# Hybrid decoder step with 32 experts: when the weights of experts 1 to 3 are issued

### What does this kernel compute?

```python
x = x + jnp.concatenate([y_a, y_b], axis=-1) @ w_out
x = x + _moe(_rmsnorm(x, norm_ffn), rg_w, rg_b, re_w, re_b, w_gate, w_up, w_down)
...
def _moe(h, rg_w, rg_b, re_w, re_b, w_gate, w_up, w_down):
    """Hierarchical routing per token: top-1 group, then top-2 experts within it."""
    ...
    for e in range(N_EXPERTS):
        he = jax.nn.silu(h2 @ w_gate[e]) * (h2 @ w_up[e])
        out = out + combine[:, e:e + 1] * (he @ w_down[e])
```

### Which lines change?

The semaphores of the four gathers are made earlier, so that the sync engine can wait on them. After the last projection matmul it issues the weights of expert 0 alone, waits until the gathers of experts 0 and 1 have landed, and then issues the weights of experts 1 to 3. Which bytes are moved stays as it was.

```diff
@@ route_parts
     b.w_landed = [s(f"expert_w{k}") for k in range(4)]
+    b.gathered = s.pair("e_gathered", 4)
     b.slots = expert_slots(m, b)
@@ route_parts, sync
         sp.wait_ge(prod, T)
-        for e in range(4):
+        load_expert(sp, b, io, 0, 0)
+        for k in range(2):
+            sp.wait_ge(b.gathered[k], 16)
+        for e in range(1, 4):
             load_expert(sp, b, io, e, e)
@@ expert_stage
-    gathered = s.pair("e_gathered", 4)
+    gathered = b.gathered
```

### What does the profiler show before the change?

How to read it: one execution, slowest core, us unless ns; L and a number is a source line. 1 busy time by engine, 2 the same in 40 slices (tenths; PEclk the granted TensorE clock), 3 DMA queues, 4 the chain that set the end, 5 groups by cost and what they waited for, 6 DMA issues and landing times.

```text
span 1152.5 us, 16712 instructions
## 1 busy us (share of the span) xinstructions
PE 1016.2 (88%) x6640; PEld 912.3 (79%) x6640; DVE 483.1 (42%) x894; ACT 375.8 (33%) x761; POOL 89.3 (8%) x115
## 2 busy tenths in 40 slices
PE   5789999989999999943999976999999999999920
PEld 4678999989999999943788845888888888888810
DVE  5445777795545454404666663111111111111138
ACT  5476776423253534201322221112121111111124
POOL 2000000000000000020000012112121212121100
PEclk9889999999999999956899986999999999999975
DMA  6113667326664562186122148488888878898447
GB/s 215 26 37 114 151 152 180 104 93 203 154 171 127 145 167 54 52 297 198 56 73 74 59 167 351 186 324 324 320 304 316 313 299 324 306 339 308 152 172 298
DMA packets 117804, 221.99 MB, mean 193 GB/s; under 512 B 68460, under 2 KB 81830, under 8 KB 108910
## 3 DMA queue, kind: packets, MB, share of 16 engines
q1 hardware_dynamic: 106726, 199.57, 51.5%
q0 software_dynamic: 9792, 17.19, 3.9%
q10 hardware_dynamic: 1224, 4.39, 1.0%
HBM read 192.33 MB, written 47.26 MB: 208 GB/s over the span
## 4 chain that ended last, share of the span: by engine, by line
PE 46%; DVE 3%; DMA 2%; issue 1%; ACT 0%; SPq 0%; ACTq 0%; POOL 0%; POOLq 0%; DVEq 0%
PE psum L1894 21%; PE psum L1919 10%; PE psum L1779 9%; PE psum L1876 3%; PE psum L1735 1%; DMA xg<-h_rows,slot_rows 1%; DVE x L2191 1%; DVE y L2183 1%; DVE x L2189 1%; DMA y<-expert_rows 1%; PE psum L1727 1%; PE psum L1752 0%; PE psum L1795 0%; DMA wft<-norm_ffn_t 0%; DMA expert_rows<-out,slot_rows 0%
## 5 line engine op out<-in xcount | busy, mean ns | idle before, releaser
L1090 PE MATMUL psum<-hh,wh 128*128 128x350 f32 x672 | 226.3, 337 | 9.3 <-DVE hl L803 5.4
L1090 PE MATMUL psum<-hh,wl 128*128 128x350 f32 x672 | 220.6, 328 | 0.0
L1090 PE MATMUL psum<-hl,wh 128*128 128x350 f32 x672 | 219.9, 327 | 0.0
L1090 PEld LDWEIGHTS psum<-hh,wh 128*128 128x128 f32 x672 | 130.1, 194 | 11.6 <-issue 7.6
L1090 PEld LDWEIGHTS psum<-hl,wh 128*128 128x128 f32 x672 | 129.7, 193 | 1.0 <-issue 0.3
L1090 PEld LDWEIGHTS psum<-hh,wl 128*128 128x128 f32 x672 | 129.4, 193 | 0.0
L1894 PE MATMUL psum<-xgt,wg 128*128 128x128 f32 x1088 | 129.0, 278 | 0.0
L1894 PE MATMUL psum<-xgt,wu 128*128 128x128 f32 x1088 | 127.0, 275 | 0.0
L1894 PEld LDWEIGHTS psum<-xgt,wg 128*128 128x128 f32 x1088 | 126.4, 195 | 0.5 <-issue 0.5
L1906 DVE SCALAR_TENSOR_TENSOR ge<-thx,psum 128x256 f32<-128x256 f32 x34 | 14.3, 421 | 264.4 <-ACT thx L1900 264.4
L1894 PEld LDWEIGHTS psum<-xgt,wu 128*128 128x128 f32 x1088 | 124.2, 192 | 0.0
(11 more groups left out here) (315 smaller groups left out, 1375.9 us busy)
## 6 DMA issues: line engine op xcount, KB each, us to landing
wg<-w_gate SPq DMA_DIRECT2D x34, 1024.0 KB, 4.9
wu<-w_up SPq DMA_DIRECT2D x34, 1024.0 KB, 8.0
wd<-w_down SPq DMA_DIRECT2D x34, 1024.0 KB, 11.8
wst<-w_in SPq DMA_DIRECT2D x28, 512.0 KB, 4.1
y<-expert_rows SPq DMA_DIRECT2D x16, 512.0 KB, 11.4
ck<-qkv_rows SPq DMA_DIRECT2D x9, 702.0 KB
qkv_rows<-acc SPq DMA_DIRECT2D x12, 520.0 KB, 6.0
xb<-x SPq DMA_DIRECT2D x8, 512.0 KB, 4.5
```

Of the source, the lines that this page charges most:

```text
L1090: ins = mm(ps[:, c, 0:ZC], w[:, kk, :], a[:, kk, c * ZC:(c + 1) * ZC], start=(kk == 0 and q == 0), stop=(kk == KD - 1 and q == 2))
```

### How long did it take before?

| what | us |
|---|---|
| median of 3 runs | 1156.56 |
| lowest and highest | 1156.11, 1156.86 |
| the profiled execution | 1154.18 |
| its span | 1152.5 |
| TensorE matmul busy in the span | 1016.2 (88%) |
| VectorE busy | 483.1 (42%) |
| DMA, mean rate over the span | 193 GB/s |

### What was expected?

The prediction took TensorE to starve for the first gathers, then to be the limit to the last expert. With 5.3 us from the first gather and 0.2 from the second turn, 1156.6 - 5.5 = 1151.1 us, range 1149.0 to 1153.8.

### Faster or slower?

Run time stayed within half a per cent, down by 0.46%.

The changed kernel took 1151.08 us (median of 5, 1150.73 to 1151.65) against 1156.81 us (5 runs, 1156.11 to 1157.97). The ratio is 0.9954, 95% interval 0.9941 to 0.9966: faster by 0.46%. The profiled execution took 1151.65 us with a span of 1149.9 us.

A forecast was written before the change was run, and what follows sets the result against it.

The forecast's parts named there:

- The main cause: At the first experts TensorE starves for gathered rows, DMA share 1.02; with less weight traffic it starts at 696.6, not 701.9.
- Ahead of the gathered rows: In the DMA engines at 690 to 700 us: 12.6 MB of weights stand before the gathered rows; the change leaves 3.1 MB.
- The rival of a gather that is slow by itself: First gather: slow by row-by-row fetch, not the queue; TensorE still starts near 702, time 1156.5 us; within 0.2% had 0.10.
- The gather's own time: First gather, four sharing the engines: 3.3 us instead of 8.6, from a nearly quiet indirect transfer's 2.58 us.
- Nothing is given back: Expert 1's weights, issued near 698, land near 708, before matmuls want them at about 716; experts 2 and 3 follow.
- The clock: TensorE's clock as experts start, at half (0.50): its rise moves with the work; some 3 us shift is worth 1.5 us either way.
- The gain stays: From the first experts to the last expert TensorE is the limit, so the 5.5 us gained are kept.
- The sum: Whole kernel: 5.3 us at TensorE's start and perhaps 0.2 at the second turn; 1156.6 - 5.5 = 1151.1 us.

### Why was the prediction right, and which of its steps missed?

In what follows a turn is the transposes of one expert's gathered rows, gate_up its products with the gate and up weights, and down the product behind them. The extra table is made by 36 matmuls of 48 columns (4.1 us), which run between gate_up of expert 0 and the turn ahead of gate_up of expert 1. There are two profiles of the kernel before and two of the changed one.

**The main cause, right.** The first experts start sooner because the gathers of their rows no longer share the DMA engines with the 9.4 MB of weights of experts 1 to 3. The first gather took 8.6 and 8.7 us from issue to landing in the two profiles of the kernel before and 4.3 us in both of the changed kernel; the second took 10.67 and 10.65 us, and 5.0 and 5.1. The gain follows the traffic. Counted from the first gather's issue, gate_up of expert 0 starts and the last scatter of an expert's rows is issued at:

| weights of experts 1 to 3 | gate_up 0 | last scatter | measured ratio |
|---|---|---|---|
| all at the end of the projection (before) | 14.07, 14.04 | 411.75, 411.79 | 1 |
| issued right behind the second gather's issue | 12.30 | 409.30 | 0.9984 (0.9972 to 0.9996) |
| expert 1 early, 2 and 3 behind the landing | 11.04 | 408.44 | 0.9970 (0.9961 to 0.9980) |
| all behind the landing (the change) | 9.33, 9.30 | 407.68, 407.46 | 0.9954 and 0.9963 |

**"Ahead of the gathered rows", too narrow.** The prediction saw the gather stuck behind the 12.6 MB that were issued before it. It shares with them rather than queues behind them. In the kernel before, the last tensor of expert 2 was issued 9.5 us before the first gather and landed at 710.2, some 8 us after it:

```profile
L1821 SPq DMA_DIRECT2D wd<-w_down x1: 452/452/452, 683.8 to 683.8; - x1
...
DMA to landing us min/median/max: 26.4/26.4/26.4
```

And with the weights issued 1.1 us behind the second gather, that gather took 8.91 us instead of 5.0.

**The rival of a gather that is slow by itself, false.** The prediction's strongest way to no gain was that fetching row by row takes 8.6 us whatever else moves. With the engines nearly quiet it took 4.3.

**The gather's own time, too small.** The prediction put 3.3 us, derived from a scatter's 2.58 us, and so 5.3 us gained at the first turn. It was 4.3 us, and 4.25 us gained. The distance from there to gate_up shrank by 0.5 us, not 0.2, since the second turn now waits only for ScalarE's copies.

**"Nothing is given back", wrong in its working.** Expert 1's weights were forecast to land near 708, from 7.4 us at 424 GB/s and 2 us latency after an issue near 698, and to be wanted at 716. They were issued from 700.84 on (the second gather lands at 700.8). Their last tensor was issued at 701.68 and took 14.1 us:

```profile
L1825 SPq DMA_DIRECT2D wd<-w_down x1: 433/433/433, 701.7 to 701.7; - x1
...
DMA to landing us min/median/max: 14.1/14.1/14.1
```

It landed at 715.8, next to three gathers and the next experts' weights in the same engines. TensorE wanted it at 717.28: a margin of 1.5 us, not 8. So in the changed kernel the weights did give nothing back, but narrowly. When the extra table was moved behind gate_up of expert 1, so that its 4.1 us no longer lay in between, TensorE did wait 2.12 us for these weights and the kernel took 1154.72 us. So the change works here because an independent piece of TensorE work covers the late load.

**The clock, bounded but not foreseen.** The prediction let the clock's rise move by a worth of 1.5 us either way. It rose sooner after the first turn, which gave 0.95 us between gate_up of expert 0 and the extra table. Then it fell again to half for some 3 us, in both profiles of the changed kernel and in neither of before, and the stretch from the extra table to down of expert 0 took 13.67 us instead of 12.05 (from 711.73 and 716.45 to 725.40 and 728.50): 1.62 us back.

**"The gain stays", right.** The prediction had TensorE as the limit from there to the last expert. The gain was 4.07 us at down of expert 0 and 4.07 us at the last scatter.

**The sum.** 4.25 + 0.49 + 0.95 - 1.62 = 4.07 us by the first profile of each kernel, 4.33 by the second (411.79 - 407.46), against 5.5 forecast. The medians differ by 5.7 us in the first comparison (5 runs each) and by 3.8 in the second (28 and 7 runs), whose ratio (0.9963, 0.9949 to 0.9977) is 4.3 us. So the gain that the change owns is 4.1 to 4.3 us. The forecast time of 1151.1 us lay so close to the measured 1151.08 by luck: a gain of 4.1 to 4.3 us from 1156.6 gives 1152.3 to 1152.5. Where the surplus of the first comparison, over 1 us, came from isn't shown. In the eight profiles, of six kernels, the first gather's issue lay anywhere from 693.30 to 696.29, and what follows the issue of the last scatter took 46.8 to 48.7 us, so the stages outside the change vary by that much and more.

**Left open.** What makes the clock fall at about 716 in the changed kernel. It came behind 36 matmuls of 48 columns (three profiles) or behind 2.12 us of idle time (one), and five profiles have those matmuls with no fall behind them (in the one with the idle time the fall came ahead of them). With the table moved in the kernel before it fell with the DMA engines idle, so DMA traffic isn't needed for it; there the mean clock was 0.934 in nine of twelve runs and 0.937 in three, so executions of one kernel differ in it.

### What carries over to other kernels?

A small transfer that the critical path waits for is slowed by bulk loads in the same engines, both those issued ahead of it and those issued just behind it on another queue; if the bulk has slack, hold it until the small one has landed, not only until it is issued. Then check the slack with the landing time of such a load in the trace, not with bytes over bandwidth (here the last of three 1 MB tensors landed 14.1 us after its issue, where 3.1 MB at 424 GB/s gives 7.4), and keep some independent work between. Look also at what the wait is for: in this kernel gate_up waits for `w_down`, which it doesn't read, along with the two tensors that it does. Where executions drift ahead of a change, count from the last event that both kernels share.

### What did the runs show of the hardware that was not expected?

- A gather issued 1.1 us ahead of the weights still took 8.91 us instead of 5.0; the prediction had counted only what was issued ahead of a gather.
- TensorE's clock can fall from full to half while its records show it busy throughout: 1.00 in 712 to 714 and 0.98 in 714 to 716, then 0.50 in 716 to 718, at a busy share of 100%, behind 4.1 us of 48-column matmuls. The Trainium skill, "TensorE: Matmul & The Clock Gate", section "Part 1: The HAM clock gate", says that the point at which the clock rises varies between runs of one kernel; the two profiles of before agree in a small way (the first half of gate_up, in which it rises, took 5.67 and 5.76 us).
